# Feed-forward blocks in the output-projection stage, weights fetched earlier, scores over 128 rows, another order in the closing multiply

## What was changed

The output projection takes four banks for its products and transposes instead of its former eight (two pairs for products, two single banks for transposes), and the two left carry feed-forward blocks: in step t from 9 on one block (hidden tile, 512 tokens) where its rows are there, with SiLU made of Exp, Ln and Exp. The feed-forward weights go through a ring of eight, of which the first four pairs are asked for in the gate stage; `w_fd` comes in 11 parts. The three barriers are gone; `inherit` passes on the waits of what lay at the same place. To make room, the pooled branch (`mixedT`) goes to DRAM and comes back late in the attention. K is kept in two copies, in each of which the other head's 64 rows are zero, so that scores are matmuls over 128 rows; each K tile takes two copies on ScalarE, and GpSimd writes the zeros. The closing multiply of the attention (`emit_norm`) runs in another order of its axes, with Ln reading in that order. Rows of `x` and `y` are fetched ahead.

```diff
--- before.py
+++ after.py
...
     y = nc.dram_tensor("y", [S, D], F32, kind="ExternalOutput").ap()
+    mx_dram = nc.dram_tensor("mx_dram", [128, 8192], BF16, kind="Internal").ap()
...
         stat = f32v(O_SM + 360, 128)
-        O_V = A + 8192
-        O_QK = A + 20480
+        O_V = A + 4096
+        O_QK = A + 16384
...
         oattnT = bfv(A, 4096).rearrange("p (j t) -> p j t", j=4)
-        mixedT = bfv(A + 4096, 4096).rearrange("p (g t) -> p g t", g=4)
+        mixedT = bfv(O_QK + 6144, 4096).rearrange("p (g t) -> p g t", g=4)
...
         g0 = f32v(O_C1, 1024)
-        Wu = bfv(O_QK + 2048, 2048).rearrange("p (c f) -> p c f", c=8)
...
+        Wu = bfv(O_WR + 2048, 2048).rearrange("p (c f) -> p c f", c=8)
...
-            QT = [bfv(O_QK + s_ * 2048, 1024) for s_ in range(4)]
-            KT = [bfv(O_QK + s_ * 2048 + 1024, 1024) for s_ in range(4)]
+            QT = [bfv(O_QK + s_ * 3072, 1024) for s_ in range(4)]
+            KT = [[bfv(O_QK + s_ * 3072 + 1024 + h_ * 1024, 1024) for h_ in range(2)] for s_ in range(4)]
...
             issue_qk(0)
             issue_v(0)
+            tk.inherit(tuple(("wr", i) for i in range(4, 8)), ("Wu",))
...
             def vones(s_):
-                tk.op("pool", lambda e, o_=Vn[s_][:, :, :, 64:128]: e.memset(o_, 1.0), (), (("Vone", s_),))
-
+                tk.op("pool", lambda e, o_=Vn[s_][:, :, :, 64:128]: e.memset(o_, 1.0), (), (("Vone", s_), "pms"))
+
+            def kzero(s_):
+                for h_ in range(2):
+                    z = slice(64 - 64 * h_, 128 - 64 * h_)
+                    tk.op("pool", lambda e, o_=KT[s_][h_][z, :]: e.memset(o_, 0.0), (), (("Kz", s_), "pms"))
+
+            xr_old = tuple(("xr", i) for i in range(3))
+            p1_old = (tuple(("grp", g, i) for g in range(4) for i in range(NT)) + tuple(("hbf", i) for i in range(3)))
+            tk.inherit((("Vone", 1),), xr_old)
             vones(0)
+            kzero(0)
+            vones(1)
...
             def flush_R(lag=0.0):
                 while pendR and pendR[0][5] + lag <= clock[0]:
-                    k, q_, dst, res, src, _ = pendR.pop(0)
+                    k, q_, outs, res, _, _ = pendR.pop(0)
                     MM(bank(k), rotR, qs[q_], start=False, stop=True, reads=(("qs", q_), "smbf"), writes=(("ps", k),),
                        mark=True, shared=True)
-                    ACT(dst, src, AF.Copy, reads=(("ps", k),), writes=(res,))
+                    for dst, src in outs:
+                        ACT(dst, src, AF.Copy, reads=(("ps", k), ("Kz", res[1])), writes=(res,))
...
+                    b_ = buf if h_ is None else buf[h_]
+                    if m == 1 and g == 0:
+                        outs.append((b_[pr, tsl], bank(k)[pr, :]))
+                    elif m == 1 and g == 1:
+                        outs.append((b_[pr, :].rearrange("p (c l) -> p c l", c=4)[:, :, tb * 128:(tb + 1) * 128],
+                                     bank(k)[pr, :].rearrange("p (l c) -> p c l", c=4)))
+                    else:
+                        outs.append((b_[pr, :].rearrange("p (c b a) -> p c b a", c=4, b=4)[:, :, :, tb * 32:(tb + 1) * 32],
+                                     bank(k)[pr, :].rearrange("p (a b c) -> p c b a", b=4, c=4)))
                 made[("u", u)] = made.get(("u", u), 0) + 1
-                pendR.append((k, q_, dst, ("QK", slot, m, tb), src, clock[0]))
+                pendR.append((k, q_, outs, ("QK", slot, m, tb), None, clock[0]))
                 if m == 1 and tb == 3:
                     if u + 4 < 12:
                         issue_qk(u + 4)
@@ -567,15 +584,16 @@
             flush_R()
             MIX_ALL = tuple(("mixT", g, tb) for g in range(4) for tb in range(4))
             u_old = tuple(("u", i) for i in range(NT))
-            p1_old = (tuple(("grp", g, i) for g in range(4) for i in range(NT)) + tuple(("xr", i) for i in range(3)) +
-                      tuple(("hbf", i) for i in range(3)))
-            c_old = ("Wu", "C1b", "C1i", "wgrp")
...
             tk.inherit(tuple(("PT", i) for i in range(6)), ("C1g",))
-            tk.inherit(tuple(("Vone", s_) for s_ in (1, 2, 3)), p1_old)
-            tk.inherit(tuple(("QK", s_, m, tb) for s_ in (1, 2, 3) for m in range(2) for tb in range(4)), c_old)
+            tk.inherit(tuple(("Vone", s_) for s_ in (2, 3)), p1_old)
+            for s_, old in ((1, ("C1b", "wgrp")), (2, MIX_ALL), (3, MIX_ALL + ("C1i",))):
+                tk.inherit((("Kz", s_),) + tuple(("QK", s_, m, tb) for m in range(2) for tb in range(4)), old)
             tk.inherit(tuple(("oat", j, hh) for j in range(4) for hh in range(2)), u_old)
             for s_ in (1, 2, 3):
-                vones(s_)
+                kzero(s_)
+                if s_ > 1:
+                    vones(s_)
             pbanks[0] = [5, 6, 7]
             sbanks = [4]
 
...
-                        r_ = Qv[pr, n // 4, :, a0:a0 + 64]
...
+                    MM(o_, KT[slot][hh][:, n * 128:(n + 1) * 128], r_, reads=qk + (("Kz", slot),), writes=(("ps", k),), mark=(m == len(tl) - 1))
                 p_ = pt_i[0] % 6
                 pt_i[0] += 1
                 assert p_ not in live.values()
...
                 dn_i[0] += 1
-                ACT(den[d_][orow, :], bank(c)[drow, :], AF.Ln, reads=(("ps", c),), writes=(("den", d_),))
+                ACT(den[d_][orow, :].rearrange("p (a b) -> p a b", b=4),
+                    bank(c)[drow, :].rearrange("p (b a) -> p a b", b=4), AF.Ln, reads=(("ps", c),), writes=(("den", d_),))
                 ACT(den[d_][orow, :], den[d_][orow, :], AF.Exp, reads=(("den", d_),), writes=(("den", d_),), scale=-1.0)
-                TT(oattnT[orow, jp, :].rearrange("p (a b c) -> p c b a", b=4, c=4)[:, c, :, :],
-                   bank(c)[orow, :].rearrange("p (b a) -> p b a", b=4),
-                   den[d_][orow, :].rearrange("p (b a) -> p b a", b=4), ALU.mult,
+                TT(oattnT[orow, jp, :].rearrange("p (a b c) -> p c a b", b=4, c=4)[:, c, :, :],
+                   bank(c)[orow, :].rearrange("p (b a) -> p a b", b=4),
+                   den[d_][orow, :].rearrange("p (a b) -> p a b", b=4), ALU.mult,
                    reads=(("ps", c), ("den", d_)), writes=(("oat", jp, hh),))
 
             def emit_PV(i):
...
                     emit_S(i + 1)
                 for q_ in pv_at.get(i, ()):
                     emit_PV(q_)
+                if i == 148:
+                    tk.inherit(tuple(("mx2", g) for g in range(3)), tuple(("QK", 1, m, tb) for m in range(2) for tb in range(4)))
+                    for g in range(3):
+                        DMA("sp", "mx%d" % g, mixedT2[:, g, :], mx_dram[:, g * 2048:(g + 1) * 2048], reads=("mxd",),
+                            writes=(("mx2", g),))
+                if i == 156:
+                    tk.inherit((("mx2", 3),), tuple(("QK", 2, m, tb) for m in range(2) for tb in range(4)))
+                    DMA("sp", "mx3", mixedT2[:, 3, :], mx_dram[:, 6144:8192], reads=("mxd",), writes=(("mx2", 3),))
                 if i == 122:
                     tk.inherit(("Wpb",), (("Wv", 0), ("Wv", 1)))
                     DMA("pool", "w8", Wpb, w_pbr.rearrange("(g c) d -> c g d", c=128), writes=("Wpb",))
...
             tk.retoken("c1", tuple(("C1g", j) for j in range(3)))
             pbanks[0] = [4, 5, 6, 7]
             ab_i = [0]
+            fring = [bfv(o_, 512).rearrange("p (c f) -> p c f", c=8)
+                     for o_ in [A + 25600 + i * 512 for i in range(6)] + [A + 18432, A + 18944]]
+
+            def issue_ffn(f):
+                for i_, wsrc in enumerate((w_fg, w_fu)):
+                    s_ = (2 * f + i_) % 8
+                    DMA("pool", "f%d" % s_, fring[s_],
+                        wsrc[:, f * 128:(f + 1) * 128].rearrange("(c p) f -> p c f", p=128), writes=(("fr", s_),))
+
             LOOK = 4
             clock[0] += 100.0
             while cur[0] is not None:
...
                 while g_done[0] < min(2 * idx + 2 + LOOK, 64):
                     for _ in g_step(g_done[0], True):
...
             DUMP("msumT", msumT[:, 0, :], tuple(("ms", 0, tb) for tb in range(4)))
 
...
+            tileB = [f32v(O_OP + 5120 + i * 1024, 1024) for i in range(3)]
+            hbf2 = [bfv(O_OP + 8192 + i * 512, 512) for i in range(3)]
...
             g3 = f32v(O_C1 + 2048, 1024)
             h2T = hT
-            big_i = [0]
-            tl_i = [0]
+            op_old = tuple(("wr", i) for i in range(8)) + ("Wpb",) + tuple(("sg", i) for i in range(8))
...
+            Wd = bfv(A + 4096, 11264).rearrange("p (f d) -> p f d", f=NF)
+            tk.inherit(tuple(("hid", f, tb) for f in range(4) for tb in range(4)),
+                       tuple(("oat", j, hh) for j in range(4) for hh in range(2)))
+            tk.inherit(tuple(("hid", f, tb) for f in range(4, 12) for tb in range(4)),
...
 
             def p4_s1(i):
                 sl = i % 3
-                DMA("sp", "x%d" % sl, xring2[sl], x[i * 128:(i + 1) * 128, :], writes=(("xr", sl),))
...
@@ -853,7 +905,10 @@
```

(189 more changed lines are left out.)

47 lines of the change are left out of this document (21 added, 26 removed).

## The program it belongs to

```python
h = rms_norm(x, norm_mix_pre[l])
proj = h @ w_in[l]                                               # (B, S, IN_WIDTH)
u_pool, q, k, v, g_pool, g_attn = jnp.split(proj, split_pts, axis=-1)
y_pool = pool_mixer(u_pool, w_pool_grp[l], pool_scale[l]) @ w_pool_br[l]
q = apply_rope(q.reshape(B, S, N_HEADS, HEAD_DIM), cos, sin)
k = apply_rope(k.reshape(B, S, N_HEADS, HEAD_DIM), cos, sin)
v = v.reshape(B, S, N_HEADS, HEAD_DIM)
for gi, (window, dil) in enumerate(ATTN_GROUPS):
    ...
    o, lse = dilated_window_attention(q[:, :, hs], k[:, :, hs], v[:, :, hs], dil, radius)
    ...
wts = jax.nn.softmax(jnp.stack(lses, axis=0), axis=0)            # (G, B, S, Hg)
o_attn = jnp.sum(wts[..., None].astype(v.dtype) * jnp.stack(outs, axis=0), axis=0)
y_attn = o_attn.reshape(B, S, ATTN_OUT) @ w_attn_br[l]
mix = (jax.nn.sigmoid(g_pool) * y_pool + jax.nn.sigmoid(g_attn) * y_attn) @ w_out[l]
x = x + rms_norm(mix, norm_mix_post[l])
h2 = rms_norm(x, norm_ffn_pre[l])
f = (jax.nn.silu(h2 @ w_ffn_gate[l]) * (h2 @ w_ffn_up[l])) @ w_ffn_down[l]
x = x + rms_norm(f, norm_ffn_post[l])
```

## Where the time went without the edit

| | before |
|---|---|
| median of 3 runs | 1276.79 us (1275.88 to 1277.36) |
| the profiled execution, its own time | 1277.6 us |
| its span, slowest core | 1276.1 us (the others 1265.1 to 1275.6) |
| TensorE (PE) busy | 1147.3 us, 90% |
| VectorE (DVE) busy | 538.9 us, 42% |
| ScalarE (ACT) busy | 449.9 us, 35% |
| GpSimd (POOL) busy | 97.5 us, 8% |
| granted TensorE clock, mean over the cores | 0.961 to 0.970 |
| chain that ended last | PE 77%, DMA 9%, DVE 6%, ACT 4%, issue 4% |

### Profiler output for the unedited kernel

How to read it: one execution, slowest core, us unless ns; L and a number is a source line. 1 busy time by engine, 2 the same in 40 slices (tenths; PEclk the granted TensorE clock), 3 DMA queues, 4 the chain that set the end, 5 groups by cost and what they waited for, 6 DMA issues and landing times.

```text
span 1276.1 us, 18467 instructions; the slowest of 8 cores (1265.1 to 1276.1 us)
## 1 busy us (share of the span) xinstructions
PE 1147.3 (90%) x6504; PEld 562.0 (44%) x6504; DVE 538.9 (42%) x718; ACT 449.9 (35%) x833; POOL 97.5 (8%) x172
## 2 busy tenths in 40 slices
PE   0599999989899989979999885779999999999997
PEld 0266565434465433434444342334444444444443
DVE  1456445577564775463334585112211121122232
ACT  2453335445463554652222586111111111111211
POOL 2020200000000010001000011001111111000000
PEclk9999899989999999989999997989999999999999
DMA  9975232111301062118200586973533433023332
GB/s 203 219 119 55 26 34 25 16 19 18 34 10 17 10 83 26 17 50 99 17 1 1 169 234 167 163 78 34 50 34 34 45 38 33 3 97 119 112 99 99
DMA packets 113145, 86.43 MB, mean 68 GB/s; under 512 B 89632, under 2 KB 96928, under 8 KB 112800
## 3 DMA queue, kind: packets, MB, share of 16 engines
q0 software_dynamic: 100672, 40.43, 28.0%
q1 hardware_dynamic: 12384, 44.83, 10.9%
HBM read 106.79 MB, written 16.78 MB: 97 GB/s over the span
## 4 chain that ended last, share of the span: by engine, by line
PE 77%; DMA 9%; DVE 6%; ACT 4%; issue 4%; POOL 0%; DVEq 0%; ACTq 0%; SPq 0%; POOLq 0%
PE ps L172 65%; PE ps L169 11%; DVE arena L186 5%; ACT arena L183 3%; DMA arena<-w_fg 3%; DMA arena<-x 3%; DMA arena<-w_in 3%; DVE arena L189 1%; PE ps L175 1%; DVE ps L186 1%; ACT arena L256 0%; POOL arena L209 0%; DVE arena L200 0%; DVEq L68 0%; ACTq L68 0%
## 5 line engine op out<-in xcount | busy, mean ns | idle before, releaser
L172 PE MATMUL ps<-arena 128*128 128x512 bf16 (+2 forms) x4616 | 1001.5, 368 | 46.5 <-DMA arena<-w_fg 12.9
L172 PEld LDWEIGHTS ps<-arena 128*128 128x128 bf16 (+1 forms) x4616 | 427.6, 99 | 571.9 <-issue 143.7
L183 ACT ACTIVATE arena<-ps 128x512 bf16<-128x512 f32 (+4 forms) x540 | 338.9, 637 | 735.1 <-PE ps L172 598.0
L186 DVE TENSOR_TENSOR arena<-ps,arena 128x512 bf16<-128x512 f32 (+3 forms) x288 | 243.7, 865 | 375.4 <-PE ps L172 355.7
L169 PE MATMUL ps<-arena 128*128 128x256 bf16 (+3 forms) x1632 | 188.1, 254 | 26.7 <-DVE ps L186 24.6
L186 DVE TENSOR_TENSOR arena<-arena 128x512 bf16<-128x512 bf16 (+2 forms) x224 | 130.0, 582 | 159.4 <-ACT arena L183 137.6
L169 PEld LDWEIGHTS ps<-arena 128*128 128x128 bf16 x1632 | 120.9, 108 | 76.6 <-issue 60.5
L189 DVE SCALAR_TENSOR_TENSOR arena<-ps,arena 128x1024 f32<-128x1024 f32 x32 | 41.0, 1281 | 124.5 <-ACT arena L183 124.5
L183 ACT ACTIVATE arena<-arena 128x1 f32<-128x1 f32 (+3 forms) x144 | 73.3, 526 | 49.9 <-DMA arena<-x 31.7
L209 POOL DMA_DIRECT2D arena<-w_in x47 | 41.2, 885 | 425.0 <-PE ps L172 307.0
L186 DVE TENSOR_TENSOR ps<-ps,arena 128x512 f32<-128x512 f32 x96 | 67.2, 700 | 10.0
(11 more groups left out here) (19 smaller groups left out, 33.3 us busy)
## 6 DMA issues: line engine op xcount, KB each, us to landing
arena<-x SPq DMA_DIRECT2D x32, 512.0 KB, 6.1
y<-arena SPq DMA_DIRECT2D x32, 512.0 KB, 3.8
arena<-w_in POOLq DMA_DIRECT2D x40, 256.0 KB, 5.1
arena<-y SPq DMA_DIRECT2D x16, 512.0 KB, 4.6
arena<-w_fg POOLq DMA_DIRECT2D x22, 256.0 KB, 4.3
arena<-w_fu POOLq DMA_DIRECT2D x22, 256.0 KB, 5.4
arena<-w_fd POOLq DMA_DIRECT2D x1, 5632.0 KB, 41.3
arena<-w_in POOLq DMA_DIRECT2D x6, 512.0 KB, 7.0
```

The source lines that it names most:

```text
L172: tk.op("pe", lambda e: e.matmul(out, lhsT=lhsT, rhs=rhs, start=start, stop=stop), reads, writes, mark)
L183: tk.op("act", lambda e: e.activation(out=out, in_=in_, func=func, **kw), reads, writes)
L186: tk.op(eng, lambda e: e.tensor_tensor(out=out, in0=in0, in1=in1, op=op), reads, writes)
```

## Measured

Change in run time: -5.0%.

| | before | after |
|---|---|---|
| time, comparable runs | 1275.88 to 1279.35 us | 1212.77 and 1214.72 us |
| ratio, 95% interval | 1 | 0.9502, 0.9476 to 0.9528 |
| span of the profiled execution, slowest core | 1276.1 us | 1213.2 us (the others 1206.0 to 1211.4) |
| TensorE busy | 1147.3 us | 1106.0 us |
| VectorE, ScalarE busy | 538.9, 449.9 us | 515.0, 495.2 us |

The kernel became 62 to 64 us shorter; 48 were predicted.

A forecast was written before the change was run, and what follows sets the result against it. TensorE was taken as the bound where the change acts, with its idle or slow time to be had; borders 28, clock 3, attention waits 16, K copies minus 3, steadier clock 4 sum to 48 us, so 1229 us, range 1209 to 1256.

The forecast's parts named there:

- The closing multiply: Attention: shorter strides cut 2335 ns to about 1 us, TensorE's idle time falls 16 us; a steadier clock may give 4.
- The score rows: Attention: scores of 128 rows cost TensorE nothing by themselves, 279 ns with 64 rows against 277 with 128.
- the second copies of K: Attention: split copies of K add 48 instructions to ScalarE, busy 220 of 440 us; charged 3 us.
- The borders: Gate stage's end through projection into feed-forward, 700 to 840 us: 28 of 36 us idle time back, plus 3 for the clock.
- the blocks: Output projection's second half and drain: twelve feed-forward blocks of 16 matmuls, work taken out of a stage that TensorE fills.
- the early fetch: First feed-forward weights, with a wait of 12.9 us before, are now fetched in the gate stage.
- the 12.9 us wait: Stage borders, 700 to 840 us: TensorE's one wait for the first feed-forward weights, within the 36 us of idle time.
- The way to end slower: K copies and zeroing delay scores, TensorE waits some 30 us more, clock sinks, projection blocks stall: 1300 us; slower 0.06.

## Afterwards

### Why the prediction was right in sign and short in size

The kernel went from about 1276 to about 1214 us (ratio 0.9502, 0.9476 to 0.9528), 62 us, where 48 were predicted; the measured time lies in the range given, 1209 to 1256 us. The largest single cause measured is the other order of the attention's closing multiply, some 21 us of the 62; the step that failed is the one on the score rows, which put at nothing what is worth 9 to 10 us.

**The closing multiply: right.** It was said to fall from 2335 ns to about 1 us, the author's estimate, which no row of before gives, and to give back 16 us of waits and 4 of clock. It took 1299 ns, and with its old order alone put back the kernel took some 21 us more (0.9668 of the time before, 0.964 to 0.9696). In the attention that was 23.3 us: 16.0 of idle time, 7.3 of busy time at a granted clock of 0.94 against 0.97. VectorE's queue held up the rotary products that TensorE waits for, 25.9 us with the old order and 10.2 with the new. The old order wrote bf16 elements 32 bytes apart and read PSUM with elements 4 bytes apart; the new one writes them 8 bytes apart and reads PSUM 512 bytes apart. The time fell though the read stride grew, but no run changed one of the two strides alone, so what brings the fall is not shown. In the trace of after a 128x512 multiply from PSUM that writes its bf16 elements next to each other takes 690 ns.

**The score rows: wrong, and most of the miss.** The prediction held that matmuls over 128 rows cost and bring nothing, since their mean is that of 64 rows (277 and 279 ns), and charged 3 us for the second copies of K. With 64 rows alone put back, the means stayed (273 ns) and TensorE's busy time in the attention rose by 23.8 us for the same matmuls; the stretch took 16.9 us more, the kernel some 20 us (0.9658, 0.9636 to 0.968). Matmul records overlap (896 of 277 ns fill 119.7 us), so a mean does not show how soon the next one starts: with 64-row scores between 128-row projection matmuls, the weight loads stood still for 0.42 us ahead of most groups of scores (100 of 140 in the kernel before), and the 140 groups of the attention cost some 0.17 us each (23.8 us over 140). What holds the loads back for the 0.42 us is not shown by any run; the price was 17 us, after the slower TensorE had waited 6.9 us less. The second copies of K gave 7.2 us of it back, with waits for ScalarE of 14.9 us in place of 5.4 (both measured with 64-row scores). Net, 128 rows are worth 9 to 10 us where a loss of 3 was predicted: with one copy of K and 64 rows the kernel stood at 0.9573 (0.9555 to 0.9592). The two parts, 23.3 and 9.7 us, make up nearly all of the 33.4 us by which the attention got shorter. With the 3 us charged and not due, that is 12 to 13 of the 14 us of the miss.

**The borders: right in size, wrong in cause.** 31 us were predicted from 36 us of idle time and the clock; the gate stage, the projection and the feed-forward got 33.2 us shorter together. That the two agree is luck, since two of the causes given for the 31 us, the blocks and the early fetch, do not hold. The feed-forward blocks in the projection, to which the prediction gave the drain, bring nothing measurable: without them the kernel stood at 0.951 (0.9489 to 0.9532). They wait for the SiLU of the block before, on two banks: 8.7 us of gaps in the drain, against 7.6 without them. The fetch in the gate stage, to which it gave the 12.9 us wait, brings some 3 us at most: with the weights asked for late in the projection, from 712 us on, no wait for them came back. That wait came of `w_fd`, 5.6 MB asked for ahead of the weights needed next, which then took 42.8 us to land. In the kernel before, with `w_fd` asked for six tiles later and nothing else changed, they landed in 6.6 us and the wait was gone; one of 4.4 us stood behind `w_fd` at its new place, and the comparable times fell by about 8 us. In the changed kernel the four pairs asked for ahead, the parts of `w_fd` or both may keep the wait away; they were not tried apart. The barriers are worth 6 to 9 us, from one comparable run and gaps of 4.8, 2.1 and 1.1 us in its trace. With `w_fd` moved, the projection and the feed-forward took 12.9 us less; take that, the barriers and up to 3 us for the fetch from the 33.2 us, and 8 to 14 us remain, if such parts add up. They may lie in the clock (0.98 to 1.00 in the gate stage, for one), in the order of the projection's steps and in the rows of `x` fetched ahead; these were not run by themselves, and their cause stays open.

**The way to end slower.** The prediction named 30 us of waits for the copies and zeros of K, and blocks that stall on their two banks. The copies of K did delay the scores, but by 7 us and not 30, and zeroing halves of K showed nothing: TensorE nowhere waits for GpSimd. The stall on two banks did happen; it took away the blocks' gain and no more.

### What to carry to other kernels

Equal means did not make two shapes of matmul equal in price here (273 ns each in the attention, TensorE busy 276.9 us with 128 rows and 300.7 with 64): compare TensorE's busy time in a stretch with the same instructions, and look at the weight-load row for gaps where shapes alternate. Before moving a transfer earlier, look at what was asked for ahead of it: landing times by tensor in the stretch of the wait (42.8 us there, 4.3 over the whole run) tell. Blocks put into a drain gained nothing here, since their own chain left gaps as long as those that they were to fill (8.7 us against 7.6).

### What was not expected of the hardware

- A 64-row matmul group among 128-row ones cost some 0.17 us more than the same group over 128 rows (TensorE busy 300.7 against 276.9 us in the attention, 140 groups), while the mean record of each shape stayed within 2%.
- A VectorE multiply over 64x512 went from 2335 to 1299 ns with only its write stride shorter (8 bytes in place of 32), though its PSUM operand is then read with a longer one; the ScalarE Ln that reads PSUM in that order stayed at 591 ns (592 before).
- The granted clock in the attention went with the order of the closing multiply, not with the rows in use. With 64-row scores it was 0.95 to 0.96 over the eight cores with the old order (the kernel before) and 0.98 to 0.99 with the new (one copy of K); with 128 rows 0.94 to 0.97 and 0.97 to 0.98. TensorE's idle time alone does not give it: 36.6 us went with 0.95, 36.0 us with 0.97.
